# State of the earlier rows summed transposed: raw rows stationary, decayed keys moving

## The diff under test

The operands of the state sum change places: each block of 128 columns of the raw rows is stationary and the 128 decayed keys move, so that the sum arises transposed, in the same two banks. The copies to `msb` and the eight transposes are gone, and both parts are taken from the banks themselves. VectorE's two `split_outer` stand where its copy stood.

```diff
-            def take_outer():
+            def split_outer(i):
                 act.wait_ge(st_psum, BATCHES)
-                act.activation(msb[:, 0:512], S[0][:, :], ACT.Copy).then_inc(ma_taken, 1)
-
-            def split_outer(i):
-                act.wait_ge(mT_psum, i + 1)
-                act.activation(mth[:, i * 512:(i + 1) * 512], T[1 + i][:, :], ACT.Copy).then_inc(mth_ready, 1)
+                act.activation(mth[:, i * 512:(i + 1) * 512], S[i][:, :], ACT.Copy).then_inc(mth_ready, 1)
...
-            def take_outer():
-                dve.wait_ge(st_psum, BATCHES)
-                dve.tensor_copy(msb[:, 512:D], S[1][:, :]).then_inc(mb_taken, 1)
-
             def split_outer(i):
                 dve.wait_ge(mth_ready, i + 1)
                 cols = slice(i * 512, (i + 1) * 512)
-                dve.tensor_tensor(mtl[:, cols], T[1 + i][:, :], f(mth[:, cols]), ALU.subtract).then_inc(mtl_ready, 1)
+                dve.tensor_tensor(mtl[:, cols], S[i][:, :], f(mth[:, cols]), ALU.subtract).then_inc(mtl_ready, 1)
...
             conv(54, 60)
-            take_outer()
+            split_outer(0)
+            split_outer(1)
             double_k()
             gate_scale(0)
             ln_stats(0)
-            split_outer(0)
-            split_outer(1)
             ln_stats(1)
...
-                    for n in range(2):
-                        last = pe.matmul(S[n][:, :], kt[:, b % 2, i, :], xr[:, t % XR_RING, n * 512:(n + 1) * 512],
-                                         start=(t == 0), stop=(t == PRE - 1))
+                    for k in range(KT):
+                        last = pe.matmul(S[k // 4][:, k % 4 * P:(k % 4 + 1) * P], xr[:, t % XR_RING, k * P:(k + 1) * P],
+                                         kt[:, b % 2, i, :], start=(t == 0 and k % 4 == 0),
+                                         stop=(t == PRE - 1 and k % 4 == 3), skip_group_check=True)
                 last.then_inc(st_psum, 1)
-
-            def outer_T():
...
             conv_T(1)
-            outer_T()
             own_item("gate", 1)
             start_state()
```

More of the change, by code:

```diff
@@ L250, in build @@
         em = ExitStack()
-        msb = sb("msb", [P, D], F32, em)
         mth = sb("mth", [P, D], F32R, em)
@@ L314, in build @@
         x_in, wk_in, wk_ready = [sem(f"frames_loaded{i}") for i in range(XR_RING)], [sem(f"key_weights_loaded{i}") for i in range(2)], sem("key_weights")
-        ma_taken, mb_taken, mT_psum, mth_ready, mtl_ready, s0_psum = (
-            sem("outer_first_taken"), sem("outer_second_taken"), sem("outerT_psum"), sem("outerT_hi"), sem("outerT_lo"),
-            sem("start_state_psum"))
+        mth_ready, mtl_ready, s0_psum = sem("outer_hi"), sem("outer_lo"), sem("start_state_psum")
         th_raw, u_raw, gate_raw = sem("glu_gate_taken"), sem("glu_value_taken"), sem("gate_taken")
@@ L1844, in own_logits @@
                 pe.wait_ge(olr_ready, 1)
-                pe.wait_ge(mtl_ready, 2)
+                pe.wait_ge(zm_ready, BATCHES)
                 pe.matmul(T[1][:, 0:DECAYS], wup, glrTo[:, :], start=True, stop=True).then_inc(oz_psum, 1)
@@ L1952, in scores @@
                     pe.wait_ge(st_ready, 1)
-                    pe.wait_ge(mb_taken, 1)
+                    pe.wait_ge(mtl_ready, 2)
                 else:
@@ L1995, in weigh_values @@
                 else:
-                    pe.wait_ge(mtl_ready, 2)
+                    pe.wait_ge(kt_ready, BATCHES)
                 rows = slice(0, CHUNK if c % 2 == 0 else P)
```

## The computation

```python
h = rmsnorm(x, norm_g)
proj = h @ w_in
...
k_end = kc * jnp.exp(b_last - b)
S = jnp.exp(b_last[:, 0])[..., None] * S + jnp.einsum('bshd,bshv->bhdv', k_end, vc)
```

## The kernel as it stood

| | before |
|---|---|
| device time, median of 3 runs | 226.16 us (225.98 to 227.09) |
| the profiled execution: span of its slowest core, core 7 | 225.5 us (cores: 221.5 to 225.5) |
| granted TensorE clock, core 7 | 1.000 |
| PE busy | 213.0 us (94%), 1435 matmul instructions |
| DVE busy | 161.3 us (72%) |
| ACT busy | 123.5 us (55%) |
| state sum (L1779) | 56 matmul records, 25.0 us |
| chain that ended last, by engine | PE 23%, DVE 16%, issue 3%, ACT 3% |

### One profiled run, no edit

One profiled execution on the slowest core, in us unless ns is written; L12 is line 12 of the kernel. 1 busy time (PEld: TensorE's weight loads), 2 busy tenths in 40 slices (PEclk: granted clock), 3 DMA queues, 4 the chain that ended last, 5 costly groups with the idle time before them and its releaser, 6 DMA issues. The chain is left out here.

```text
span 225.5 us, 4034 instructions; the slowest of 8 cores (221.5 to 225.5 us)
## 1 busy us (share of the span) xinstructions
PE 213.0 (94%) x1435; PEld 186.6 (83%) x1435; DVE 161.3 (72%) x404; ACT 123.5 (55%) x282; POOL 28.1 (12%) x48
## 2 busy tenths in 40 slices
PE   8989998999998999999899898899999989799995
PEld 8979997999998696996855647889997866599994
DVE  0269844638659946989838899787989998987311
ACT  2599434646894548329658105979965874432000
POOL 2000020100320450003200005410000005000000
DMA  5998499989999599993942100051620364028511
GB/s 103 212 306 275 119 212 298 319 173 284 302 296 313 201 260 324 297 328 88 301 155 58 49 0 0 0 128 65 205 74 0 112 197 131 3 54 207 115 48 48
DMA packets 19139, 37.54 MB, mean 167 GB/s; under 512 B 3504, under 2 KB 9008, under 8 KB 18992
## 3 DMA queue, kind: packets, MB, share of 16 engines
q1 hardware_dynamic: 19120, 37.30, 57.3%
HBM read 35.82 MB, written 1.47 MB: 165 GB/s over the span
## 5 line engine op out<-in xcount | busy, mean ns | idle before, releaser
L1065 DVE SCALAR_TENSOR_TENSOR wl<-wraw,const,wh 128x512 fp32r<-128x512 f32 (+2 forms) x40 | 26.3, 696 | 16.0 <-ACT wh L670 15.9
L1690 PE MATMUL J<-xh,wh 128*128 128x264 f32 (+1 forms) x112 | 33.3, 297 | 1.1 <-DVE gate L1250 0.6
L1690 PE MATMUL J<-xl,wh 128*128 128x264 f32 (+1 forms) x112 | 32.3, 289 | 0.0
L1690 PE MATMUL J<-xh,wl 128*128 128x264 f32 (+1 forms) x112 | 32.3, 288 | 0.0
L670 ACT ACTIVATE wh<-wraw,const 128x512 fp32r<-128x512 f32 (+2 forms) x40 | 25.5, 673 | 11.6 <-DMA wraw<-w_kvq 4.4
L1736 PE MATMUL J<-wk,xp 128*128 128x144 f32 x224 | 29.1, 287 | 0.6 <-DMA xp<-earlier 0.6
L1736 PEld LDWEIGHTS J<-wk,xp 128*128 128x128 f32 x224 | 28.0, 190 | 0.9 <-ACT kvg L694 0.8
L1182 DVE SCALAR_TENSOR_TENSOR acc<-u,cwh,acc 128x294 f32<-128x294 f32 x60 | 27.4, 519 | 1.2 <-ACT acc L748 1.2
L1779 PE MATMUL S<-xr,kt 128*128 128x512 f32 x56 | 25.0, 592 | 0.0
L595 POOL TENSOR_TENSOR rinv<-msq,mhalf 128x1 f32<-128x1 f32 x14 | 13.8, 988 | 71.7 <-ACT junk L679 71.6
L1690 PEld LDWEIGHTS J<-xh,wh 128*128 128x128 f32 x112 | 21.2, 189 | 1.6 <-DVE gate L1250 0.8
(11 more groups left out here) (286 smaller groups left out, 499.4 us busy)
## 6 DMA issues: line engine op xcount, KB each, us to landing
xp<-earlier SPq DMA_DIRECT2D x14, 512.0 KB, 12.6
xr<-earlier_rows SPq DMA_DIRECT2D x14, 512.0 KB, 9.2
wraw<-w_out SPq DMA_DIRECT2D x16, 256.0 KB, 3.1
first_raw<-w_conv SPq DMA_DIRECT2D x8, 256.0 KB, 8.0
wraw<-w_q SPq DMA_DIRECT2D x8, 256.0 KB, 8.8
wraw<-w_ag SPq DMA_DIRECT2D x8, 256.0 KB, 9.5
wraw<-w_gates SPq DMA_DIRECT2D x8, 256.0 KB, 3.5
xo<-window SPq DMA_DIRECT2D x8, 243.0 KB, 8.2
```

Source lines behind the costliest of these rows:

```text
L1065: dve.scalar_tensor_tensor(lo, src, gain[:, k:k + 1], f(hi), ALU.mult, ALU.subtract).then_inc(w_lo, 1)
L1690: last = pe.matmul(bank[0:n, 0:xb - xa], w, x[:, k, xa:xb], start=(k == 0 and m == 0), stop=(k == KT - 1 and m == 2))
```

## On the chip

New time over old: 1.0145, so slower.

The change makes the kernel slower: 230.35 us (median of 5 runs) against 227.09 us for the kernel before in 5 runs beside it; the ratio is 1.0145 with a 95% interval of [1.0086, 1.0204], about 3.3 us. The profiled execution took 230.34 us, and its slowest core, core 1, spans 228.4 us.

What follows compares the result with a forecast made beforehand. The prediction took TensorE as nearly always at work, except behind the state sum, where it waits for VectorE. It summed 226.16 + 1.25 + 0.4, less about 0.3, to 227.5 us, range 226.0 to 228.9.

Steps and rivals of the forecast that it cites:

- The transposes' 1.04 us would bring nothing: Before gate projection 1: dropping the eight transposes (1.04 us) would not move its start, which VectorE's list sets.
- VectorE reaches `gate_scale(0)` about 1.25 us later: Behind the state sum: VectorE waits about 0.55 us for ScalarE, then subtracts for 1.28 us, delaying `gate_scale(0)` about 1.25 us.
- The sum costs 0.4 us more: TensorE's state sum: 224 records of 128 columns take about 24.6 us, some 0.4 us more than 56 of 512.
- The delay passes through, less 0.3 us: From `ln_stats(0)` through gate projection 2 and onward: little of the 1.25 us is won back, about 0.3 us absorbed.
- the way by which the kernel could have become faster: Behind `ln_stats(0)`: VectorE saves 1.28 us and catches up, TensorE keeps 1.04 us; about 225.0 us; chance 0.13.
- The sum of terms: Whole kernel: 226.16 us, plus 1.25 later start, plus 0.4 for the sum, less about 0.3 absorbed, gives 227.5 us.

## Afterwards

### Why the prediction was right about the direction and wrong about the size

The kernel became 3.3 us slower (ratio 1.0145). **The main cause is a wait of TensorE, lengthened from 0.58 to 2.69 us by VectorE's new order, and the half clock that the wait brought to five of eight cores.** With the sum transposed and the old order, that wait is 0.94 us. On a core that kept its clock the change delays gate projection 2 by 1.2 us; on four of the five that lost it, by 3.5 to 3.7 us. With only VectorE's order put back and the sum left transposed, the loss was gone (ratio 0.998 [0.9947, 1.0013]). With the order kept and TensorE given 20 useless transposes in the wait, the clock stayed up there on every core of the trace and the ratio was 1.006 [1.0026, 1.0094]. With the order alone changed in the old kernel, the wait was 3.52 us, all eight cores lost the clock, and the ratio was 1.0195 [1.0157, 1.0233], some 4.4 us, of which the later start alone is 2.95 us.

- **The transposes' 1.04 us would bring nothing, since VectorE's list sets the start of gate projection 1.** Right: they are gone and the projection starts later.
- **VectorE reaches `gate_scale(0)` about 1.25 us later.** Right: gate projection 1 started 3.95 us after the end of the sum and not 2.73 us, so 1.22 us later, on each core.
- **The sum costs 0.4 us more.** Too small: the last 64 records take 7.31 us where 16 took 7.04, and 224 of them about 0.9 us more in all (0.27 us for each two batches, 3.5 times; the busy time of the whole sum rose from 25.0 to 26.0 us). No delay is seen from it: the sum ends at 131.4 to 133.9 us after and at 131.3 to 135.1 us before, and the kernel with the transposed sum and the old order is no slower, though a part of the cost could hide in it, as its gate projection 1 starts 0.5 us sooner behind the sum than in the kernel before.
- **The delay passes through, less 0.3 us.** Nothing was won back: from the start of gate projection 2 to the end both kernels need 79.3 to 79.6 us, or 80.7 to 81.0 us where the clock falls late. So VectorE did not catch up either, the way by which the kernel could have become faster.
- **The sum of terms, 226.16 + 1.25 + 0.4 - 0.3 = 227.5 us.** This step failed. It priced TensorE's longer wait at its length alone and left the clock out, without a reason. Gate projection 1 took 5.45 us at half clock (137.22 to 142.67 us on core 1) and 3.04 us on core 5: 2.4 us more, twice the wait's own price. That the first trace showed 1.00 in this stretch on all cores said only that a wait of 0.58 us leaves the clock alone. Another 0.9 us of the distance from 227.5 to 230.35 us is no step of the change: the kernel before, 226.16 us in its first three runs, had a median of 227.09 us in the five beside the result.

The metric is the slowest core, so it was enough that some cores lost the clock. Why the same wait of 2.69 us struck five cores and spared three isn't settled here; all eight work through the same lists. It differs from run to run too: in three more runs of the changed kernel five, three and five cores had a mean clock of 0.985 or lower, and in 18 runs of the kernel before no core had. The Trainium skill, page "TensorE: Matmul & The Clock Gate", Part 1 (on the clock gate), calls the half rate the default state, which activity releases. By that rule the trace agrees, as filling the same wait with work kept 1.00 on all eight cores. The Trainium skill says in the same part that what watches the activity does not start afresh with the kernel. By that the moment of the wait on each core would decide; no run here shows that apart.

A second fall of the clock, between 190 and 203 us and worth 1.3 us, touched three cores in the profile before, five after, one with the old order put back, five with the filled wait and four with the wait in the old kernel. The mean clocks of the runs behind the ratios speak against the change making it much more frequent: 52 of 144 cores of the kernel before stood under 0.996, as cores with that fall do, 33 of 72 with the old order put back, and 32 of 80 with the filled wait, which starts as late as the changed kernel. In the changed kernel itself the mean clock doesn't tell the two falls apart.

### What to carry to other kernels

Where an instruction is taken out ahead of a wait, ask whether that engine's or another's list sets the end of the wait, and put the work that frees a bank ahead of work whose reader comes later: here two subtractions were wanted 3 us after the emptied bank. Price a longer wait of TensorE twice, once by its length and once by the half clock behind it, and read the clock of all cores, since the slowest sets the time. Where the wait can't be shortened, useless matmuls in it can be worth their place: they won about 1.9 us here, by two ratios whose intervals just overlap.

### What the runs showed of the hardware

- A wait of 2.69 us, with only about 1.3 us of small transposes and matmuls between it and the end of the sum, cost five of eight cores their full clock (2.4 GHz) for 1.2 GHz; one of 3.52 us cost it on all eight; waits of 0.94 us, and of 0.51 us behind 2.35 us of filling, on none.
- The clock can fall after the work has resumed: on core 6 of the changed kernel 1.4 to 1.6 us after it, and on core 3 of the old kernel with the longer wait, records ran 0.12 us apart from 139.14 us on and 0.22 us apart from 140.66 us on.
- An fp32 matmul record of 128 moving columns with a new block of weights follows the last one after about 0.112 us ((7.31 - 0.28) / 63), one of 512 columns after 0.43 us ((7.04 - 0.59) / 15). Four times the weight loads cost 4% in that phase.
